# Sample attention: value products alternate over four column groups, compressions over two

### What does this kernel compute?

```python
ck = compress_blocks(kv[:, :, :2], cmp_w)          # weighted sums over cached keys and values
p_c = masked_softmax(einsum('bqhgd,bnhd->bqhgn', qg, ck[:, :, 0]), mask_c)
o_cmp = einsum('bqhgn,bnhd->bqhgd', p_c, ck[:, :, 1])
...
# selected blocks (8 of 9), chosen by p_c
s = einsum('bqhgd,bhqkpd->bqhgkp', qb, kg)
p = masked_softmax(s, m)
o_slc = einsum('bqhgkp,bhqkpd->bqhgd', p, vg)
# window of 512
s_w = einsum('bnqhgd,bnkhd->bnqhgk', qw, wb[:, :, :, 0])
o_win = einsum('bnqhgk,bnkhd->bnqhgd', masked_softmax(s_w, m_w), wb[:, :, :, 1])
o = g[..., 0:1] * o_cmp + g[..., 1:2] * o_slc + g[..., 2:3] * o_win
```

### Which lines change?

The products of a round run page by page, and within a page over the four sequences, each with its own 32 columns. The compressions alternate the two heads for each page. The compressed values of head 1 are written to partitions 32 to 63, so that its compressed product uses its own rows of the array; the transposes that go before handle two heads at once, and the products of the two heads land in two banks.

```diff
-        ckT, cv = sb("ckTs", [P, NB, 32]), sb("cv", [32, NB, P])
+        ckT, cv = sb("ckTs", [P, NB, 32]), sb("cv", [64, NB, DH])
...
-        S, TURNED, OUT = ((0, 1), (2, 3)), (4, 5), 6
+        S, TURNED, OUT, OUT_C = ((0, 1), (2, 3)), (4, 5), 6, (7, 5)
...
                 for b in range(NB):
-                    for h in range(2):
-                        for g in range(PAGES):
+                    for g in range(PAGES):
+                        for h in range(2):
                             pe.matmul(net.ps[64 * h:64 * h + 64, 0, 32 * b:32 * b + 32], past.ptok[:, b, g, 64 * h:64 * h + 64],
                                       wc[:, h, g, :], start=(g == 0), stop=(g == 3))
                 for b in range(NB):
-                    for h in range(2):
-                        for g in range(PAGES):
-                            pe.matmul(net.ps[0:32, 1 + b // 4, P * (b % 4) + 64 * h:P * (b % 4) + 64 * h + 64], wc[:, 2 + h, g, :],
+                    for g in range(PAGES):
+                        for h in range(2):
+                            pe.matmul(net.ps[32 * h:32 * h + 32, 1, 64 * b:64 * b + 64], wc[:, 2 + h, g, :],
                                       past.ptok[:, b, g, P + 64 * h:P + 64 * h + 64], start=(g == 0), stop=(g == 3))
...
-                for u in range(4):
-                    mm = pe.transpose(net.ps[0:32, 3, P * u:P * u + P], pc[:, u, :], net.ident[:])
+                for half in range(2):
+                    mm = pe.transpose(net.ps[0:64, 3, P * half:P * half + P], pc[:, 2 * half:2 * half + 2, :].rearrange("p u n -> p (u n)"), net.ident[:])
...
-                for u, (half, h) in enumerate(units):
+                for half in range(2):
                     for b in range(4):
-                        mm = pe.matmul(net.ps[32 * b:32 * b + 32, 7, 64 * u:64 * u + 64], pcT[:, u, 32 * b:32 * b + 32],
-                                       cv[:, 4 * half + b, 64 * h:64 * h + 64], start=True, stop=True)
+                        for h in range(2):
+                            u = 2 * half + h
+                            mm = pe.matmul(net.ps[32 * b:32 * b + 32, OUT_C[h], 64 * u:64 * u + 64], pcT[32 * h:32 * h + 32, half, 32 * b:32 * b + 32],
+                                           cv[32 * h:32 * h + 32, 4 * half + b, :], start=True, stop=True)
...
+                    out = lambda b: net.ps[32 * b:32 * b + 32, OUT, 64 * i:64 * i + 64]
+                    for g in range(PAGES):
+                        for b in range(4):
+                            v = past.ptok[:, 4 * half + b, g, 2 * P + 64 * h:2 * P + 64 * h + 64] if br == 0 else past.vwin[:, 4 * half + b, g, 64 * h:64 * h + 64]
+                            pe.matmul(out(b), pT[:, i % 2, g, 32 * b:32 * b + 32], v, start=(g == 0), stop=False)
                     for b in range(4):
-                        out = net.ps[32 * b:32 * b + 32, OUT, 64 * i:64 * i + 64]
-                        for g in range(PAGES):
-                            v = past.ptok[:, 4 * half + b, g, 2 * P + 64 * h:2 * P + 64 * h + 64] if br == 0 else past.vwin[:, 4 * half + b, g, 64 * h:64 * h + 64]
-                            pe.matmul(out, pT[:, i % 2, g, 32 * b:32 * b + 32], v, start=(g == 0), stop=False)
-                        mm = pe.matmul(out, pT[0:NS, i % 2, 4, 32 * b:32 * b + 32], kv[0:NS, 4, v0:v0 + 64], start=False, stop=True)
+                        mm = pe.matmul(out(b), pT[0:NS, i % 2, 4, 32 * b:32 * b + 32], kv[0:NS, 4, v0:v0 + 64], start=False, stop=True)
...
-                step.done(act.activation(pcT[:], split_free(net.ps[0:32, 3, :], u=4, n=P), ACT.Copy))
+                step.done(act.activation(pcT[:], split_free(net.ps[0:64, 3, 0:2 * P], u=2, n=P), ACT.Copy))
...
+                dve.tensor_copy(cv[:], split_free(net.ps[0:64, 1, :], b=NB, n=DH))
                 for half in range(2):
-                    dve.tensor_copy(cv[:, 4 * half:4 * half + 4], split_free(net.ps[0:32, 1 + half, :], b=4, n=P))
...
-                dve.tensor_tensor(so[:], split_free(net.ps[:, 7, 0:256], u=4, n=DH), c_gate.broadcast_to([P, 4, DH]), ALU.mult)
+                for h in range(2):
+                    dve.tensor_tensor(so[:, h:4:2], split_free(net.ps[:, OUT_C[h], 0:256], u=4, n=DH)[:, h:4:2], c_gate[:, h:4:2].broadcast_to([P, 2, DH]), ALU.mult)
```

More of the change, by code:

```diff
@@ L491, in sample_attention @@
         pT, probs = sb("pTs", [P, 2, TT, P]), sb("probs", [P, 2, T])
-        ckT, cv = sb("ckTs", [P, NB, 32]), sb("cv", [32, NB, P])
+        ckT, cv = sb("ckTs", [P, NB, 32]), sb("cv", [64, NB, DH])
         gx, grow = sb("gx", [P, 2, 24]), sb("grow", [P, 2, 2, 3])
-        pc, pcT, psum4 = sb("pc", [P, 4, 32]), sb("pcT", [32, 4, P]), sb("psum4", [P, 4, 8, 4])
+        pc, pcT, psum4 = sb("pc", [P, 4, 32]), sb("pcT", [64, 2, P]), sb("psum4", [P, 4, 8, 4])
         mx4, sum4 = sb("mx4", [P, 4]), sb("sum4", [P, 4])
```

### Where does the old version spend its time?

The page is one execution under the profiler, slowest core; times in us unless marked ns, Lnnn a source line. Parts: engine busy times, 40 slices in busy tenths (PEclk is TensorE's granted clock), DMA queues, the critical chain, the costliest instruction groups (busy, mean ns, idle before and its releaser), DMA issues. The chain is left out here.

```text
span 1925.0 us, 31769 instructions
## 1 busy us (share of the span) xinstructions
PE 1817.0 (94%) x13126; PEld 1681.7 (87%) x13126; DVE 998.6 (52%) x1705; ACT 702.3 (36%) x1436; POOL 365.9 (19%) x522
## 2 busy tenths in 40 slices
PE   8997998988999999999999999899898999999997
PEld 8996656578999999999889998776797999999997
DVE  6572553236766666222764624534545766665224
ACT  4641443133533333222534532333324433333123
POOL 0110321004222222011010003243021322221110
PEclk9996999589999999999899999877798999999998
DMA  5210650012222222232222221301231222222221
GB/s 201 67 35 12 204 171 23 1 55 77 66 77 88 77 89 76 78 89 81 74 66 88 77 81 45 154 1 66 66 102 46 89 88 78 88 77 83 80 83 66
DMA packets 53203, 152.43 MB, mean 79 GB/s; under 512 B 7219, under 2 KB 18931, under 8 KB 52419
## 3 DMA queue, kind: packets, MB, share of 16 engines
q1 hardware_dynamic: 53058, 150.40, 24.5%
HBM read 138.12 MB, written 16.39 MB: 80 GB/s over the span
## 5 line engine op out<-in xcount | busy, mean ns | idle before, releaser
L769 PE MATMUL ps<-x_high,w_high 128*128 128x288 f32 x2288 | 690.4, 302 | 25.4 <-DVE x_low L1437 14.6
L770 PE MATMUL ps<-x_low,w_high 128*128 128x288 f32 x2288 | 681.3, 298 | 0.0
L771 PE MATMUL ps<-x_high,w_low 128*128 128x288 f32 x2288 | 678.9, 297 | 0.0
L769 PEld LDWEIGHTS ps<-x_high,w_high 128*128 128x128 f32 x2288 | 434.8, 190 | 34.8 <-DVE x_low L1437 21.5
L771 PEld LDWEIGHTS ps<-x_high,w_low 128*128 128x128 f32 x2288 | 437.0, 191 | 0.0
L770 PEld LDWEIGHTS ps<-x_low,w_high 128*128 128x128 f32 x2288 | 436.0, 191 | 0.3
L746 DVE TENSOR_TENSOR w_low<-w_raw_ahead,w_high 128x1024 fp32r<-128x1024 f32 (+1 forms) x128 | 154.1, 1205 | 222.1 <-ACT w_high L741 222.0
L741 ACT ACTIVATE w_high<-w_raw_ahead 128x1024 fp32r<-128x1024 f32 (+1 forms) x128 | 130.7, 1023 | 248.1 <-PE ps L771 219.5
L769 PE MATMUL ps<-g_high,w_high 128*128 128x288 f32 x704 | 209.0, 297 | 1.7 <-ACT ub L878 1.7
L770 PE MATMUL ps<-g_low,w_high 128*128 128x288 f32 x704 | 210.0, 298 | 0.0
L771 PE MATMUL ps<-g_high,w_low 128*128 128x288 f32 x704 | 209.2, 297 | 0.0
(11 more groups left out here) (419 smaller groups left out, 2586.4 us busy)
## 6 DMA issues: line engine op xcount, KB each, us to landing
w_raw_ahead<-in_w_up SPq DMA_DIRECT2D x44, 512.0 KB, 3.6
w_raw<-in_w_up SPq DMA_DIRECT2D x44, 512.0 KB, 3.6
w_raw_ahead<-in_w_odd SPq DMA_DIRECT2D x36, 512.0 KB, 3.3
w_raw<-in_w_even SPq DMA_DIRECT2D x19, 512.0 KB, 3.5
w_raw_ahead<-in_w_down SPq DMA_DIRECT2D x16, 512.0 KB, 3.5
w_raw<-in_w_down SPq DMA_DIRECT2D x16, 512.0 KB, 3.5
ptok<-in_cache_tok SPq DMA_DIRECT2D x32, 192.0 KB, 2.5
w_raw_ahead<-in_w_mix SPq DMA_DIRECT2D x16, 384.0 KB, 3.2
```

The lines of the kernel that those rows point to most:

```text
L769: pe.matmul(out, self.high[:, s, at, :], high(k)[:, cols], start=(k == 0), stop=False)
L770: pe.matmul(out, self.high[:, s, at, :], low(k)[:, cols], start=False, stop=False)
L771: return pe.matmul(out, self.low[:, s, at, :], high(k)[:, cols], start=False, stop=(k == kt - 1))
```

### How long did it take before?

| what | value |
|---|---|
| median of 3 runs | 1914.34 us |
| the profiled execution: time, span | 1926.81 us, 1925.0 us |
| PE busy | 1817.0 us (94%) |
| DVE busy, ACT busy | 998.6 us (52%), 702.3 us (36%) |
| mean granted TensorE clock, whole span | 0.938 |
| sample attention, first compression to last copy | about 319 to 403 us |

### Faster or slower?

The kernel now needs 1.3% less time.

The changed kernel takes 1890.62 us (median of 4 runs, 1889.21 to 1897.78), the kernel before, run beside it, 1913.21 us. The medians differ by 22.6 us, 1.2%; the ratio over the runs is 0.9871, 95% interval 0.9835 to 0.9906, so the changed kernel is faster by 0.9 to 1.7%. The profiled execution of the changed kernel took 1890.49 us. The two profiles differ by more than the medians, 36.3 us in span: the profiled execution of before (1926.81 us) was longer than each of its 30 timed runs here (at most 1925.84 us).

A forecast was written before the change was run, and what follows sets the result against it. TensorE was taken to set the pace of the stage, all savings lying in one chain: 18 us in the rounds plus 6 us ahead of them made 24 us, giving 1890 us, range 1880 to 1902.

The forecast's parts named there:

- 18 us in the eight rounds: Eight rounds: value products alternating over four column groups gain 22 us, less 4 us given back at half clock.
- 6 us in the compressions ahead of them: Ahead of the rounds: 3.4 us saved, perhaps 1.5 us lost, another 1 us saved; entered in the sum as 6 us.
- That four alternating groups would overlap: Value products of a round: 40 records alternating over four column groups take about 1.1 us instead of 5.01 us.
- The step that failed: Granted clock in the rounds: 0.50 until about 380 us, then full, so the changed stage would end before it returns.
- a gain of 22 us: Value products of the eight rounds: about 31 us before, 9 us after at 1.1 us each.
- 4 us given back: Last rounds: scores and transposes, at full clock before, would run at half clock, costing 4 us.
- The rival that the early return of the clock is the whole gain: Rounds: the clock's earlier return, not the shorter products, makes the gain; the prediction gave this no size or chance.
- near 30 us if the clock rose earlier: Whole kernel: if the clock rises earlier than assumed, the gain nears 30 us instead of 24; no separate chance given.
- The forecast loss: Dense stage behind the rounds: clock stays 0.50, costing over 20 us, giving 1916 us; chance of slower 0.03.
- not 1.5: First compression, ahead of the rounds: would lose perhaps 1.5 us of its 4.5 us.
- not by 3.4 us: Second compression, 7.3 us in one column group: should nearly halve with two, saving 3.4 us.
- 1 us was forecast: Ahead of the rounds: one copy, two transposes and part of the compressed product save another 1 us.

### Why was the prediction right, and which step of it was wrong?

The prediction was a gain of 24 us to 1890 us: 18 us in the eight rounds (a round is the scores, transposes and value products of one unit and branch) and 6 us in the compressions ahead of them. Measured were 22.6 us and 1890.62 us.

**The main cause is that the value products of a round stopped running one column group after another.** A column group here is the 32 columns of the array that hold one sequence. In the trace the 40 records of a round (two a product) took 5.01 us at the granted clock of 0.50 (the lower of its two levels) and 2.94 us at 1.00; alternated over four column groups they take 1.04 and 0.91 us. TensorE set the pace of the rounds, so a round went from 8.75 to 4.77 us at the low clock and from 4.99 to 2.96 us at the full one. With the clock back early in both kernels (six extra products ahead of the rounds) the eight rounds took 39.65 us in the old order and 23.37 us in the new one, 16.3 us less, and the kernels' medians were 1906.96 and 1888.66 us. The new order alone, without the rest of the change, gave a ratio of 0.9928 (0.99 to 0.9956), about 14 of 1919 us; the rest of the change alone 0.9966 (0.9937 to 0.9995), about 6.5 us. Their product is 0.9894, which lies in the interval of the whole, 0.9835 to 0.9906.

**That four alternating groups would overlap was right.** It was read from the compressed value product, which alternated already before (25 to 34 ns a record at the low clock), and 1.1 us a round was forecast. The 32 records over the cached pages now take 1.01 us at the low clock (349.09 to 350.10), where four times 8 records took 4 x 0.99 us: a factor of 3.9. The Trainium skill, in "TensorEngine Tiling (Array Packing)", section "Theoretical Speedup", gives up to 4x for a dimension of at most 32; the trace agrees with 3.9. It is not the wait for a running sum that spaced the old records: in the old second compression, where all products share one column group, records start 55 to 56 ns apart at the full clock, also at every eighth, where a new sum begins.

**What frees the overlap is not settled: taking turns, or fewer changes of rows between the products.** The products of the new tokens use 64 rows where those over the pages use 128, and in the old order TensorE changed between the two for each sequence: the weight loads behind such a change show a wait of 0.17 us, put down to issue, at the low clock. In the new order a round's products hold one such change, not seven. The Trainium skill, in "TensorEngine Tiling (Array Packing)", section "Key Properties", says that a change of tiling mode drains the engine; the waits at those places agree, and no run here took the changes away alone. The old first compression shows why this matters. Its two heads ran in blocks of four products, each block in a column group of its own, with no change of rows between them, and its 128 records took 35 ns each (4.52 us), not far above the 31 ns with alternating heads (3.92 us). So blocks did overlap there without taking turns, and in the old rounds they did not. Of the 3.97 us that a round's products lost at the low clock 2.95 us lie in the records over the pages and 1.02 us in those of the new tokens; the part of the changes in either was not measured.

**The step that failed is the clock.** The prediction took the moment of 380 us, at which the clock came back in the one profile of before, for a property of the kernel. From that it counted three of the eight old rounds at their low price and one between (a gain of 22 us) and let the changed kernel run all its rounds at the low clock (4 us given back). But the moment varies between executions: in a second profile of the unchanged kernel it was 363 us, and the rounds took 46.2 instead of 53.7 us. In the profile of the changed kernel it was 351 us, in the second of its rounds. So the old rounds cost less in that second execution than the count said, and the new rounds lost less than the 4 us; the two errors have opposite signs. The sizes of the terms were about right. (Of the old rounds' products the mixed round took 3.76 us, not 4.2, and three of the last four 3.2 us, not 2.9; the sum of 31 us stands.) With the clock low for most of the rounds on both sides, as the prediction had it, the rounds took 53.7 us before and 33.4 us with the new order alone, 20.3 us less, and with the clock back early on both sides 16.3 us. The 18 us forecast lie between. That the total came within 1.4 us of the measured one is in part luck, as the share of such executions is not known. The profile that the forecast was read from was longer than every timed run of that kernel, 1926.81 us against medians of 1913 to 1919.

**The rival that the early return of the clock is the whole gain falls.** With everything but the new order, the profiled execution had its clock back at 352 us, as early as the changed kernel, and its rounds still took 42.3 us against 25.8. With the new order alone the clock was back only at 376 us, and the kernel was still 0.7% faster. What the clock adds to the gain in one execution or the next is not settled by these runs, nor is what sets the moment of its return. The prediction had put the gain near 30 us if the clock rose earlier. In the pair of first profiles, where it did, the stage up to the dense one is 32.6 us shorter (88.05 to 55.44 us), but the medians still differ by 22.6 us.

**The forecast loss did not come.** It was that the clock would stay low into the dense stage behind, at a price of over 20 us. (45 us at half the clock cost 22.5 us by that count, and added to 1890 us that is about 1912 us, not the 1916 us stated.) That stage began at 0.50 in both kernels and was back at 1.00 after about 4 us before (407.28 to 411.4 us) and 6 us after (376.08 to 382.0).

**Ahead of the rounds 6 us were forecast, and the traces show 4.5.** The first compression lost 0.6 us (4.52 to 3.92), not 1.5, since its two heads overlapped already. The second fell by 2.3 us (7.33 to 5.00, 324.50 to 329.50), not by 3.4 us, since a hole of 0.96 us stands in it. The copies, the transposes and the compressed product gave the other 1.6 us, where 1 us was forecast.

**Where the gain ends.** At the full clock a round is now a chain: transposes on TensorE (0.7 us), ScalarE's two copies (0.91 us from the end of the transposes to the scores that wait for them), the next scores (1.35 us), together 2.96 us as the trace has it. The products lie under the copies: the scores behind them wait 0.17 us for the second copy. That a round at the full clock would be no shorter without them follows from this wait and was not tried. At the low clock it was: without the products over the cached pages a round took 4.64 us instead of 4.77, so little is left to gain from them there. The time of that kernel, 0.9903 of the one before against 0.9871 for the changed kernel, does not price them, since its clock stayed low through all rounds.

### What carries over to other kernels?

Small products whose outputs lie in different column groups can overlap almost whole if the program issues them in turn: put the loop over the column groups innermost, the accumulation over the pages outside of it, and the products of another row count behind all of them. Look first whether they overlap already, as the blocks of the first compression did (35 ns a record, 31 after). Price such a change by the rate of a product in the same kernel that alternates already, and then look for the next chain: here the copies of another engine hide what is left. Where the granted clock changes within the stage, take a second profile before counting rounds at one level or the other, and compare variants at a like clock.

### What did the runs show of the hardware?

- The clock stayed at 0.50 for very different times in the same stage, with TensorE busy nearly without a gap in the rounds: until 381 and 363 us in two executions of one kernel (it fell at about 336 us in both). It stayed so through all rounds in the profiled execution without the products over the pages. With six products of 128x128 by 512 columns put ahead of the rounds the low stretch lasted about 7 us in both kernels that had them, and the kernel before became 0.36% faster by this extra work (ratio 0.9964, 0.9939 to 0.999).
- Behind 54 records of the alternated second compression TensorE stood still for 0.96 us, in every kernel with that order (0.85 to 0.98 us in four profiles) and in none with the old one. No experiment was made on it.
- The records of four column groups started in fours: at the low clock four of them within about 20 ns and the next four 107 ns after the first, where one group alone had one record every 107 ns.
